# Eight-core encoder trunk: head norms taken token-major, early scores, and an odd layer with scaled-identity biases and tiles loaded in the attention

## The edit

Five things, in the order of time.

- Head norms. Squares are no longer rounded and split. For each block of up to 128 tokens the squares are the stationary operand in fp32 and two columns of `m.headmean` move, so that a block's two head means come out with tokens on partitions (`ms`). ScalarE takes roots of at most six columns; VectorE inverts them and spreads each over 64 columns (`lay_factors`); TensorE turns every block by a transpose (`fs`); `finish` reads the factors from PSUM. In the order, `fs` of unit i-2 stands behind `mm` of unit i and `ms` of unit i-1.
- Early scores. `score` becomes a function that the key stage calls too: score 0 ahead of the last `ms`, score 1 ahead of the last `fs`. The masks are made in `place_queries`, which comes one unit earlier. The scores use other banks.
- Memory. Four staging slots, the later `h1` (`x_query`) and the masks lie in memory that is taken once for the whole kernel; the S5 part uses it before. SyncE sends six tiles and `x_query` during the attention, behind a wait for the edge scores.
- Output tiles of the even layer. Three matmuls of 208 columns per weight slice, all into one bank region; one addition; no separate x1: ScalarE's high half and VectorE's low half take the gain on the way.
- Biases. Instead of sixteen bias planes, two: the distances, and the distances times the root of two, split. Eight identities scaled by powers of two are made on ScalarE after the root; a bank takes one matmul of 416 columns and one of 208.

```diff
+        add_stage(m, always.take("w_raw", NSTAGE[0] * KD * P), NSTAGE[0])
+        m.whi3, m.wlo3 = add_split(m, always, "a", NSPLIT[0])
         m.w_loaded = [sem("w_loaded") for _ in range(NSTAGE[1])]
         assign_slots(m)
 
+        m.mask, m.ident8 = always.take("diagonal_mask", HD, BF16), always.take("ident_by_8", P, BF16)
+        m.rows = always.take("s5_rows", 2 * TC * NCH)
+        m.xring = always.take("x_ring", 3 * KD * PIECE)
+        add_stage(m, m.xring, NSTAGE[1] - NSTAGE[0])
+        m.h1 = m.rows[:, 0:8 * NQ].rearrange("p (k n) -> p k n", k=8)
+        m.x_loaded = sem("x_query_loaded")
         states = Area(nc)
-        m.rows = states.take("s5_rows", 2 * TC * NCH)
         m.ca = states.take("ca", 2 * G2 * (TC + 1) * GC)
-        m.xring = states.take("x_ring", 3 * KD * PIECE)
         m.uq = states.take("u_query", G * NYC).rearrange("p (g c) -> p g c", g=G)
         m.vc0 = states.take("s_query", G2 * (ODD + NYC))
...
     plan = Plan()
     for key in order:
-        plan.add(key, {"y": "gelu", "mm": "dve", "turn": "dve"}.get(key[0], "act"))
+        plan.add(key, {"y": "gelu", "mm": "dve", "turn": "dve", "fs": "dve"}.get(key[0], "act"))
     ring = m.ring(m.banks, plan)
     index = plan.index
-    y_parts, cleared, m.q_placed = (m.sem(x) for x in ("y_parts", "cleared", "q_placed"))
-    m.key_ring, m.finished, m.last_product = ring, finished, index["mm", len(units) - 1]
-    zeroed, tree_done, sq_rounded, sq_split = (m.sem(x) for x in ("zeroed", "tree_done", "sq_rounded", "sq_split"))
+    y_parts, cleared, m.q_placed, m.masks_ready = (m.sem(x) for x in ("y_parts", "cleared", "q_placed", "masks_ready"))
+    m.key_ring, m.last_product = ring, index["mm", len(units) - 1]
+    m.pair_kept = [index["fs", units.index(("k", p, NCHUNK - 1))] for p in range(NPAIR)]
...
         rested = TILE["v3"] + 1
         for u, (kind, p, c) in enumerate(units):
-            w = place(u)[1].stop - place(u)[1].start
-            pool.wait_ge(sq_rounded, u + 1)
-            if u >= 1:
-                ring.wait_filled(pool, index["ms", u - 1])
-            pool.tensor_tensor(squares_lo[:, 0:w], squares[u % 2][:, 0:w], squares_hi[u % 2][:, 0:w].bitcast(F32),
-                               ALU.subtract).then_inc(sq_split, 1)
             while rested < NT0 and rested in rounded_after(u):
...
+            if key == ("ms", len(units) - 1):
+                pe.wait_ge(m.q_placed, 2)
+                pe.wait_ge(m.masks_ready, 1)
+                m.early_score(pe, 0)
+            elif key == ("fs", len(units) - 1):
+                m.early_score(pe, 1)
             if key[0] == "v":
...
-                dst, cols, gain = place(u)
-                w = cols.stop - cols.start
-                pe.wait_ge(sq_split, u + 1)
                 ring.wait_free(pe, n)
-                nc.tensor.matmul(ring.bank(n)[:, 0:w], m.headmean, squares_hi[u % 2][:, 0:w], start=True, stop=False)
-                nc.tensor.matmul(ring.bank(n)[:, 0:w], m.headmean, squares_lo[:, 0:w], start=False,
-                                 stop=True).then_inc(ring.filled, 1)
+                if key[0] == "ms":
+                    pe.wait_ge(squared, u + 1)
+                    for b, lo, hi in blocks(u):
+                        last = nc.tensor.matmul(ring.bank(n)[0:hi - lo, 2 * b:2 * b + 2], squares[u % 2][:, lo:hi],
+                                                m.headmean[:, ::HD].bitcast(F32), start=True, stop=True, skip_group_check=True)
+                else:
+                    pe.wait_ge(laid_out, u + 1)
+                    for b, lo, hi in blocks(u):
+                        last = nc.tensor.transpose(ring.bank(n)[:, lo:hi],
+                                                   spread[u % 2][0:hi - lo, b].rearrange("p h d -> p (h d)"),
+                                                   m.ident[0:hi - lo, 0:hi - lo])
+                last.then_inc(ring.filled, 1)
 
...
                 if u >= 2:
-                    act.wait_ge(finished, u - 1)
+                    ring.wait_filled(act, index["ms", u - 2])
                 ring.wait_emptied(act, n)
                 act.activation(squares[u % 2][:, 0:w], dst, ACT.Square).then_inc(squared, 1)
-                act.wait_ge(squared, u + 1)
-                act.activation(squares_hi[u % 2][:, 0:w], squares[u % 2][:, 0:w], ACT.Copy).then_inc(sq_rounded, 1)
                 kind, p, c = units[u]
...
+                if u >= 2:
+                    act.wait_ge(laid_out, u - 1)
+                full = [b for b, lo, hi in blocks(u) if hi - lo == P]
+                b, lo, hi = blocks(u)[-1]
+                act.activation(root[u % 2][:, 0:2 * len(full)], ring.bank(n)[:, 0:2 * len(full)], ACT.Sqrt,
+                               bias=m.eps).then_inc(rooted, 1)
+                act.activation(root[u % 2][0:hi - lo, 2 * b:2 * b + 2], ring.bank(n)[0:hi - lo, 2 * b:2 * b + 2], ACT.Sqrt,
+                               bias=m.eps[0:hi - lo]).then_inc(done, 1)
             elif key[0] == "y":
...
-            dst, cols, gain = place(u)
-            r = root[u % 2][:, 0:cols.stop - cols.start]
+        def lay_factors(u):
+            r = root[u % 2][:, 0:2 * len(blocks(u))]
+            if u >= 2:
+                ring.wait_filled(dve, index["fs", u - 2])
+            dve.wait_ge(rooted, u + 1)
             ring.wait_emptied(dve, index["ms", u])
             dve.reciprocal(r, r).then_inc(inverted, 1)
             dve.wait_ge(inverted, u + 1)
-            dve.scalar_tensor_tensor(dst, dst, gain, r, ALU.mult, ALU.mult).then_inc(finished, 1)
+            nb = len(blocks(u))
+            dve.tensor_copy(spread[u % 2][:, 0:nb], bc(r.rearrange("p (b h) -> p b h", h=2), 3, HD)).then_inc(laid_out, 1)
+
+        def finish(u):
+            dst, cols, gain = place(u)
+            n = index["fs", u]
+            ring.wait_filled(dve, n)
+            dve.scalar_tensor_tensor(dst, dst, gain, ring.bank(n)[:, 0:cols.stop - cols.start], ALU.mult,
+                                     ALU.mult).then_inc(ring.emptied["dve"], 1)
 
         def keep_turned(kk):
...
                 keep_turned(3)
-            finish(u - 1)
-            if u == YAT + 2:
+            if u > first:
+                lay_factors(u - 1)
+            if u != first + 1:
+                finish(u - 1 if u == first else u - 2)
+            if u == YAT + 1:
                 place_queries()
+        lay_factors(len(units) - 1)
+        finish(len(units) - 2)
         finish(len(units) - 1)
 
...
         return slice(EW * i, EW * i + EW)
 
-    zset = [m.wide[i][:, :] for i in range(NSETS)]
+    zset = [m.wide[i + 1][:, :] for i in range(NSETS)]
     ebank = m.banks[7][:, 0:NE]
...
                 m.key_ring.wait_emptied(eng, i)
 
+    def score(pe, i):
+        n = keys_of(i)
+        if i >= NSETS:
+            pe.wait_ge(opened, i - NSETS + 1)
+        else:
+            left_by_keys(pe, (2 * i + 2, 2 * i + 3))
+        if i % 3 == 0:
+            m.key_ring.wait_emptied(pe, m.pair_kept[i // 3])
+        z = zset[i % NSETS]
+        for c in (slice(0, BANK), slice(BANK, n)):
+            nc.tensor.matmul(z[:, c], qd[:, i, :], m.kT[:, i // 3, c], start=True, stop=True, skip_group_check=True)
+        nc.tensor.matmul(z[:, n - HD:n], m.identb, mask, start=False, stop=True,
+                         skip_group_check=True).then_inc(scored, 1)
+
+    m.early_score = score
+
     def sync_part(sp_):
         m.key_ring.wait_filled(sp_, m.last_product)
         sp_.dma_start(wglu, a["w_glu"]).then_inc(glu_loaded, 16)
         send_tiles(m, sp_, NT0 + NREADY)
+        sp_.wait_ge(e_scored, 1)
+        send_tiles(m, sp_, NT0 + NREADY + 2)
+        sp_.dma_start(m.h1, a["x_query"]).then_inc(m.x_loaded, 16)
+        send_tiles(m, sp_, NT0 + NREADY + NSTAGE[1])
 
     def tensor_part(pe):
-        def score(i):
...
 
-        pe.wait_ge(m.q_placed, 2)
-        score(0)
-        score(1)
-        pe.wait_ge(m.finished, pair_finished(NPAIR - 1))
-        left_by_keys(pe, (4, 5, 6, 7))
+        m.key_ring.wait_emptied(pe, m.pair_kept[NPAIR - 1])
+        left_by_keys(pe, (0, 1, 6, 7))
         score_edges()
         for i in range(NTL + 2):
             if i + 2 < NTL:
-                score(i + 2)
+                score(pe, i + 2)
             elif i + 2 == NTL:
                 glu()
...
                             e = lo_by(k // 2)
                             pe.wait_ge(mix_lo_done[e], sum(1 for j in range(k // 2 + 1) if lo_by(j) == e))
-                        nc.tensor.matmul(b[:, 0:2 * NQ].rearrange("p (j n) -> p j n", j=2), whi[:, k], both[:, :, k, :],
-                                         start=(k == 0), stop=False, skip_group_check=True)
-                        last = nc.tensor.matmul(b[:, 0:NQ], wlo[:, k], mhi[:, k, :], start=False, stop=(k == KD - 1),
-                                                skip_group_check=True)
+                        for j, (w, x) in enumerate(((whi, mhi), (whi, mlo), (wlo, mhi))):
```

(56 more changed lines are left out.)

100 lines of the change are left out of this document (45 added, 55 removed).

## The program it belongs to

```python
z = _rmsnorm(h, norm_g) @ w_in                       # even layer
q = _rmsnorm(q.reshape(bsz, L, SB_HEADS, HEAD_DIM), q_g)
k = _rmsnorm(k.reshape(bsz, L, SB_HEADS, HEAD_DIM), k_g)
y_sb = _stick_breaking(q, k, v).reshape(bsz, L, SB_WIDTH) * jax.nn.silu(g_sb)
y = jax.nn.gelu(_s5_scan(u, ...)); y = y * jax.nn.sigmoid(y @ w_glu + b_glu)
h = h + concatenate([y_sb, y * jax.nn.silu(g_ssm)]) @ w_out
...
z = _rmsnorm(h, norm_g) @ w_in                       # odd layer
s_band = einsum(q, k) * scale - slopes * dist        # ALiBi: slopes 2 ** (-(head + 1) / 2)
p = _softmax_with_sink(concatenate([s_meta, s_band]), sink)
h = h + (o * jax.nn.silu(gate)) @ w_out
```

## The kernel as it stood

| | us |
|---|---|
| median of 3 runs | 461.61 (461.33 to 462.28) |
| the profiled execution | 459.39 |
| its span on the slowest core (7) | 457.6 |
| spans of the other cores | 450.1 to 456.7 |
| busy: TensorE / VectorE / ScalarE / GpSimd | 387.6 / 345.2 / 211.1 / 70.0 |

### One profiled run, no edit

The page is one execution under the profiler, slowest core; times in us unless marked ns, Lnnn a source line. Parts: engine busy times, 40 slices in busy tenths (PEclk is TensorE's granted clock), DMA queues, the critical chain, the costliest instruction groups (busy, mean ns, idle before and its releaser), DMA issues. The chain is left out here.

```text
span 457.6 us, 7657 instructions; the slowest of 8 cores (450.1 to 457.6 us)
## 1 busy us (share of the span) xinstructions
PE 387.6 (85%) x3003; PEld 350.9 (77%) x3003; DVE 345.2 (75%) x709; ACT 211.1 (46%) x379; POOL 70.0 (15%) x73
## 2 busy tenths in 40 slices
PE   0899994985889998998899959899977978799677
PEld 0899994975889998997876936566876878699367
DVE  7776989599299998658760596999655999867790
ACT  5755412244622202534541536778354455737820
POOL 1000022200330400355620210322000210000000
PEclk9999997897999999999999979999989599979979
DMA  7995459940055110022100050100039457932021
...
DMA packets 16852, 48.06 MB, mean 105 GB/s; under 512 B 5504, under 2 KB 6016, under 8 KB 16672
## 3 DMA queue, kind: packets, MB, share of 16 engines
...
q0 software_dynamic: 768, 2.16, 3.1%
...
...
## 5 line engine op out<-in xcount | busy, mean ns | idle before, releaser
L230 PE MATMUL wide<-x_hi,w_hi_a 128*128 128x352 f32 (+1 forms) x216 | 69.0, 319 | 19.7 <-DVE w_lo_a L216 19.7
L230 PE MATMUL wide<-x_lo,w_hi_a 128*128 128x352 f32 (+1 forms) x216 | 68.0, 315 | 0.0
L230 PE MATMUL wide<-x_hi,w_lo_a 128*128 128x352 f32 (+1 forms) x216 | 68.0, 315 | 0.0
L230 PEld LDWEIGHTS wide<-x_hi,w_hi_a 128*128 128x128 f32 x216 | 42.9, 198 | 20.1 <-issue 13.1
L209 ACT ACTIVATE w_hi_a<-w_raw_a 128x1024 fp32r<-128x1024 f32 x32 | 33.4, 1051 | 31.7 <-PE bank L230 14.3
L1214 DVE RECIPROCAL squares<-squares 128x352 f32<-128x352 f32 (+1 forms) x16 | 34.0, 2123 | 14.6 <-ACT squares L1107 14.6
L230 PEld LDWEIGHTS wide<-x_lo,w_hi_a 128*128 128x128 f32 x216 | 42.9, 199 | 0.0
L230 PEld LDWEIGHTS wide<-x_hi,w_lo_a 128*128 128x128 f32 x216 | 42.8, 198 | 0.0
L216 POOL TENSOR_TENSOR w_lo_a<-w_raw_a,w_hi_a 128x1024 fp32r<-128x1024 f32 x13 | 32.7, 2520 | 61.8 <-ACT w_hi_a L209 61.7
L1018 PE MATMUL wide<-w_hi_a,x_hi 128*128 128x256 f32 (+1 forms) x104 | 29.3, 282 | 4.3 <-PEq L432 2.5
L216 DVE TENSOR_TENSOR w_lo_a<-w_raw_a,w_hi_a 128x1024 fp32r<-128x1024 f32 x19 | 23.6, 1243 | 9.6 <-ACT w_hi_a L209 9.6
...
## 6 DMA issues: line engine op xcount, KB each, us to landing
...
```

Of the source, the lines that this page charges most:

```text
L230: ins = nc.tensor.matmul(out, w[:, k], x[:, k, cols], start=(k == 0 and n == 0), stop=(k == KD - 1 and n == 2))
```

## A guess before measuring

Bounds: TensorE in the products, a handoff chain at the turn, a DMA then VectorE in the odd layer's first half. 4.0 + 8.6 + 0.8 = 13.4 us off: 446.0 profiled, 448.2 from the median; range 443 to 455.5.

## Timing with the edit

Run time went down by 3.3%.

| | before | after |
|---|---|---|
| median, us | 461.47 (459.71 to 462.28, 4 runs) | 445.82 (445.15 to 446.39, 4 runs) |
| ratio | | 0.9665, 95% interval 0.9633 to 0.9697 |
| profiled execution, its span | 459.39, 457.6 (core 7) | 446.21, 444.5 (core 2) |
| busy: TensorE / VectorE / ScalarE / GpSimd | 387.6 / 345.2 / 211.1 / 70.0 | 392.5 / 303.9 / 202.9 / 61.3 |

The forecast was 448.2, made from 446.0 for the profiled execution, which then took 446.21. The kernel before stood at 459.4 to 460.0 in the later comparisons of this study, so part of the difference of the two medians (15.65 us) is its own spread; the profiled executions differ by 13.2. By the 0.9682 of a later comparison the gain is 14.6 us.

What follows compares the result with a forecast made beforehand.

Steps and rivals of the forecast that it cites:

- Norms on TensorE: Product stage: block sums and transposes add 10.1 us, removed matmuls and waits save 8.9; net +1.2 us on TensorE.
- The rule weighed: Product stage: skill's warning that PSUM-cycling norm groups could swing TensorE's clock; sum left unchanged, by the rule second rival.
- The turn: Last product to VectorE's edge-tile pass: early scores and shorter handoffs cut 16.35 us to 11.15, 5.2 us less.
- Loads in the attention: Odd layer's start: the 8.0 us load of x_query and tiles moves into the attention, where DMA share is 0.03.
- Output tiles: Eight even-layer output tiles: TensorE becomes the bound at 2.66 us each, first tile 4.2; last ends at +24.3.
- ScalarE's queue: After the last output tile: ScalarE is the chain, identities 2.2 us; first key block at +34.35 instead of 42.95.
- the four bias blocks: Odd layer's first part: 7.8 us of VectorE work on biases goes away.
- Score groups: Odd layer: fewer moving columns take a group from 0.77 us to about 0.57; four groups gain 0.8 us.
- The start of the attention: Rival at the attention: edge scores come no earlier, only the odd layer's 9.4 us remain, 452.2 us; chance 0.08.
- Handoffs: Rival in the norms: late handoffs or dearer sums cost 4 to 7 us, giving 452 to 455; chance 0.12.
- The clock did not fall there: Rival in the product stage: TensorE's clock falls to 1.2 GHz in parts, kernel ends slower; chance 0.04.
- larger: Rival: clock kept up in odd layer's second half and cheaper sums, 3 to 6 us more, 442 to 445; chance 0.13.

Runs made afterwards that it cites:

- a later comparison: Kernel after measured again, side by side with the filled-wait kernel, against the kernel before: 445.10 us, ratio 0.9682.
- The doubled sums: Every sum product of the head norms issued twice, in the kernel after: 455.03 us, ratio 0.9888.
- the biases alone: Kernel before with only the biases changed; loads, wide eo products and scaled x1 as before: 456.24 us, ratio 0.9929.

## Afterwards

### Why the prediction came out as it did

*Norms on TensorE: right in form and near in size.* A block's sum was priced at 0.167 from the turning of the roots and takes 0.177. From start to start over the whole section on core 3, the sums take 6.7 us (6.3 taken) and the transposes 3.3 (3.8 taken), together the 10.1 of the forecast. What went away on core 3 was 4.95 us of wide products (4.0 taken) and 4.6 of waits (4.9 taken): 9.6 for 8.9. So the section grew by 1.05 us against the undisturbed cores and by 0.55 in the mean, for 1.2 forecast. The doubled sums show that they lie on the bound engine and that nothing hides them.

*The rule weighed.* In the kernel after the clock stays at 1.00 from 190 to 269 us. The Trainium skill (TensorE: Matmul & The Clock Gate, "A second HAM failure mode: psum-queue depth-cycling") says that matmul groups which cycle through PSUM banks with small idle times can make the clock swing between its levels. The trace of this stage after the change doesn't show that: the waits are gone. The prediction took the clock of before from core 7 alone; cores 0 and 4 of before did fall to 0.50 once, for about 4 us, so the rule had more for it than the earlier trace rows shows. The doubled sums come near to it too, at a mean of 0.79 for 8 us on four cores, with no wait in the trace.

*The turn: size right.* -5.4 for -5.2. The runs split it into 3.2 for the norm chain and 2.2 for the early scores. That the latter work partly through the clock wasn't in the argument, which ran the scores at the pace of the earlier trace rows; they went at 1.53 and 1.64 us where 2.0 was taken. From the first edge score to VectorE's pass it is 4.43 us, for 4.45 forecast.

*Loads: the step that failed.* "Loads in the attention" was given the transfer of 8.0 us at the head of the chain as what it removes, and what bounds the kernel was told as "a DMA, then VectorE". The sum for the odd layer was right because it was built from TensorE's pace of the new form and not from the load. In the kernel after, the early loads are worth nothing that the time shows (445.59 without them, 445.1 to 445.8 with). On the kernel before, alone, they are worth 3.7 us of the reduction and about 2 us of the time (458.04 against 459.9).

*Output tiles: pace right, first tile mis-sized on the profiled core.* The tiles are spaced 2.68 us (2.66 forecast). The first tile took 5.22 us on the profiled core and the second 2.90, at a clock of 0.50, where 4.2 was taken from a range of 4.2 to 5.3: the 24.38 us of the chain stand against 22.9 from the same start. On four cores (0, 3, 4 and 5) it took 4.3 to 4.4 us, near the value taken. On core 7, which kept its clock, it took 2.7 and the reduction comes at 30.8; with a dip at 32.4 or at 33.5 to 33.9. What the prediction did not price is that the wide form was quicker: with TensorE as the bound, 24 narrow products take 2.68 us per tile and the wide ones 2.41, so this part of the change gave back 1.8 us up to the reduction.

*ScalarE's queue: right, identities priced too high.* ScalarE is what VectorE's reduction waits for, as said; eight identities take 1.70 us for 2.2. From the last tile's addition to the reduction it is 9.1 us for 10.05, which pays for most of the first tile. Of the four bias blocks that the prediction prices at 7.8 us only three stood ahead of the reduction (the last operation of the fourth starts at 405.1 us on core 7 of before); the sum didn't use that figure.

*Score groups.* 0.59 us for 0.57 forecast (393.29 to 393.88 in the chain), 0.77 before. The mean of the end section hides the gain. It is 54.7 us on three cores of after and 56.5 on five, and what sets them apart is a fall of the clock right at the last q transposes: the clock's mean there is 0.66 on core 0 (385 to 390 us) and 1.00 on core 2 (389.8 to 394.8). Before, two cores had this fall, in the kernel after five. From the last q transposes to the turning of the gates, the cores without it take 20.9 us before (six cores) and 20.2 after (three), and 20.2 with the biases alone: 0.65 us less, for 0.8 forecast. Whether the change makes this fall more frequent stays open; a second profile of the kernel after has it on one core of eight.

*The rivals.* The start of the attention passed through whole (58.34, 58.14). Handoffs were not late: TensorE waits for no spread factor in the products. The clock did not fall there. Of "larger", the clock of the odd layer's second half was not better: its sections did not shrink. The early scores' part in keeping the clock up at the turn stood in no rival.

*The number, and what of it is luck.* The profiled execution was met within 0.2 us, and part of that is luck. The prediction subtracted from core 7 of before, and the slowest core of after is core 2: it began the norms 4.15 us later (187.56 against 183.41) and took 3.6 us less in the end section (54.65 against 58.26, where core 7 of before had lost time at a clock of 0.50 at the last q transposes). Neither stands in the forecast, and they nearly cancel. The mean span over the cores, which such things move less, fell by 12.4 us for the 13.4 forecast. The 2.4 us between 448.2 and 445.82 are the 2.2 by which the median of before stood above its profiled execution: carried over to the kernel after, where the median is 0.4 below.
